# Sums of squares of the DeltaNet heads as two rounded products instead of one full-precision product

## What was changed

The squares are split in two fp32r parts: ScalarE copies them with rounding into an upper part, and VectorE subtracts that from the squares, which gives the rounded remainder. TensorE then multiplies ones (rounded once into `d_unit`) with both parts into the same PSUM bank. The parts lie in memory that other tiles of the phase leave free at that moment; the remainder takes the place of the squares.

```diff
+            d_unit = sb("d_unit", [P, P], f32r)
...
+        d_up = [at_up[:], eg_up[:]]
+        d_osq = d_kb[:].rearrange("p n c -> p (n c)")
...
 # ScalarE
+            def square_upper(h, j):
+
+                act.wait_ge(dn_sq, 2 * h + j + 1)
+                nc.scalar.activation(d_up[j], d_r[j][:], ACT.Copy).then_inc(dn_up, 1)
+
+            def output_upper(h, hf):
+
+                act.wait_ge(dn_osq, 2 * h + hf + 1)
+                nc.scalar.activation(kb_parts[:, half_of(1 - hf)], d_osq[:, half_of(hf)], ACT.Copy).then_inc(dn_up, 1)
+
             def silu(h, j):
...
                     nc.scalar.activation(d_r[j][:], d_x[j][:], ACT.Square).then_inc(dn_sq, 1)
+                    square_upper(h, j)
...
+            nc.scalar.activation(d_unit[:], ones[:], ACT.Copy).then_inc(dn_up, 1)
             for j in range(3):
                 silu(0, j)
+            for j in range(2):
+                square_upper(0, j)
             exp_ln_tables()
             beside()
             root_of(0, 0)
...
                         nc.scalar.activation(d_kb[:, 0:4, :].rearrange("p n c -> p (n c)"), z_bank[1][:], ACT.Square).then_inc(dn_osq, 1)
+                        output_upper(i, 0)
                         nc.scalar.activation(d_o[:, 0:HALF], z_bank[1][:], ACT.Copy)
                 act.wait_ge(dn_scan_mm, 16 * i + 16)
+                act.wait_ge(dn_prod[0], o_use(i))
                 nc.scalar.activation(d_kb[:, 4:8, :].rearrange("p n c -> p (n c)"), c_bank[:], ACT.Square).then_inc(dn_osq, 1)
+                output_upper(i, 1)
...
 # TensorE
-            def squares_sum(g, sq, use):
+            def squares_sum(g, upper, lower, use):
 
                 pe.wait_ge(dn_taken[g], use)
-                nc.tensor.matmul(d_bank[g][:], ones[:], sq[:, HALF * g:HALF * g + HALF], start=True, stop=True).then_inc(dn_prod[g], 1)
+                nc.tensor.matmul(d_bank[g][:], d_unit[:], upper, start=True, stop=False)
+                nc.tensor.matmul(d_bank[g][:], d_unit[:], lower, start=False, stop=True).then_inc(dn_prod[g], 1)
 
             for j in range(2):
                 beside()
-                pe.wait_ge(dn_sq, j + 1)
+                pe.wait_ge(dn_low, DLOW0 + j + 1)
                 for g in range(2):
-                    squares_sum(g, d_r[j], 1 + j)
+                    squares_sum(g, d_up[j][:, half_of(g)], r_low[j][:, half_of(g)], 1 + j)
...
 # VectorE
                 nc.vector.tensor_tensor(d_r[j][:], d_x[j][:], d_x[j][:], ALU.mult).then_inc(dn_sq, 1)
+
+            def square_lower(h, j):
+
+                dve.wait_ge(dn_up, DUP0 + 1 + low_count(h, j) - DLOW0)
+                nc.vector.tensor_tensor(r_low[j][:], d_r[j][:], d_up[j].bitcast(f32), ALU.subtract).then_inc(dn_low, 1)
+
+            def output_lower(h, hf):
+
+                dve.wait_ge(dn_up, DUP0 + 1 + out_count(h, hf) - DLOW0)
+                t = d_osq[:, half_of(hf)]
+                nc.vector.tensor_tensor(kb_parts[:, half_of(hf)], t, kb_parts[:, half_of(1 - hf)].bitcast(f32), ALU.subtract).then_inc(dn_low, 1)
+
+            for j in range(2):
+                square_lower(0, j)
...
                         if n == 1:
                             limited(i + 1)
+                            square_lower(i + 1, 0)
+                        if n == 2:
+                            square_lower(i + 1, 1)
...
+                    if n == 4:
+                        output_lower(i, 0)
                     beside()
                     beside()
+                output_lower(i, 1)
                 beside()
                 if nxt:
                     scale_q(i + 1)
```

More of the change, by code:

```diff
@@ L149, in hybrid_decoder_layer @@
             d_vn = sb("d_vn", [P, P])
-            sb("kept_attention", [P, 1944])
+            d_unit = sb("d_unit", [P, P], f32r)
+            sb("kept_attention", [P, 1816])
             d_in = [sb(f"d_in{s}", [P, 3 + S]) for s in range(3)]
@@ L153, in hybrid_decoder_layer @@
         d_X, d_B = d_gB, d_bB
+        scope[0] = ExitStack()
+        with scope[0]:
+            sb("kept_before_eg", [P, 6 * S])
+            eg_up = sb("eg_up", [P, S], f32r)
+            sb("kept_dt", [P, S])
+            at_up = sb("at_up", [P, S], f32r)
+            sb("kept_qk", [P, S])
+            kb_parts = sb("kb_parts", [P, S], f32r)
+            sb("kept_behind_kb", [P, 5 * S])
+            r_low = [sb(f"r_low{s}", [P, S], f32r) for s in range(2)]
+        d_up = [at_up[:], eg_up[:]]
+        d_osq = d_kb[:].rearrange("p n c -> p (n c)")
         d_o = d_T[:].rearrange("p n c -> p (n c)")
@@ L270, in hybrid_decoder_layer @@
         dn_loaded, dn_conv, dn_silu, dn_sq = sem("dn_loaded"), sem("dn_conv"), sem("dn_silu"), sem("dn_sq")
+        dn_up, DUP0, dn_low, DLOW0 = x_hi, 16, x_lo, 16
         dn_zsilu, dn_osq, dn_ks, dn_qs = (sem(n) for n in ("dn_zsilu", "dn_osq", "dn_ks", "dn_qs"))
@@ L589, in dn_use, with low_count, out_count @@
             return 2 + DN_USES * i + x + 1
+        def low_count(h, j):
+            return DLOW0 + 4 * h + j + 1 - (2 if h else 0)
+        def out_count(h, hf):
+            return DLOW0 + 2 + 4 * h + (2 if h < 3 else 0) + hf + 1
         def o_use(i):
@@ L1838, in _ @@
                         j = n // 2 - 1
-                        pe.wait_ge(dn_sq, 2 * i + 2 + j + 1)
+                        pe.wait_ge(dn_low, low_count(i + 1, j))
                         for g in range(2):
-                            squares_sum(g, d_r[j], dn_use(i, NDS + j))
+                            squares_sum(g, d_up[j][:, half_of(g)], r_low[j][:, half_of(g)], dn_use(i, NDS + j))
                     if n == 6:
-                        pe.wait_ge(dn_osq, 2 * i + 1)
-                        squares_sum(0, d_kb[:].rearrange("p n c -> p (n c)"), o_use(i))
+                        pe.wait_ge(dn_low, out_count(i, 0))
+                        squares_sum(0, kb_parts[:, half_of(1)], kb_parts[:, half_of(0)], o_use(i))
                     beside()
                 beside()
-                pe.wait_ge(dn_osq, 2 * i + 2)
-                squares_sum(1, d_kb[:].rearrange("p n c -> p (n c)"), o_use(i))
+                pe.wait_ge(dn_low, out_count(i, 1))
+                squares_sum(1, kb_parts[:, half_of(0)], kb_parts[:, half_of(1)], o_use(i))
             leave_phase(pe)
```

## The program it belongs to

```python
def l2_normalize(x):
    xf = x.astype(jnp.float32)
    return xf * lax.rsqrt(jnp.sum(xf * xf, axis=-1, keepdims=True) + NORM_EPS)
...
qkv = jax.nn.silu(causal_depthwise_conv(jnp.concatenate([b_q, b_k, b_v], axis=-1), conv_w[l]))
dq, dk_, dv_ = jnp.split(qkv, 3, axis=-1)
dq = l2_normalize(dq.reshape(bsz, s, DN_HEADS, DN_HEAD_DIM))
dk_ = l2_normalize(dk_.reshape(bsz, s, DN_HEADS, DN_HEAD_DIM))
...
o = gated_delta_rule(dq, dk_, dv_, beta, g).astype(x.dtype)
o = rms_norm(o, dn_norm_g[l]) * jax.nn.silu(b_z.reshape(bsz, s, DN_HEADS, DN_HEAD_DIM))
```

## Where the time went without the edit

| | before |
|---|---|
| time, median of 3 runs | 1884.52 us (1883.04 to 1884.91) |
| span of the profiled execution | 1883.8 us |
| TensorE (PE) busy | 1867.4 us, 99% |
| VectorE (DVE) busy | 1107.4 us, 59% |
| ScalarE (ACT) busy | 852.7 us, 45% |
| share of PE in the chain that ended last | 92% |
| 560 to 600 us: PE, DVE, ACT busy | 39.16, 23.55, 16.46 us |
| granted TensorE clock, 440 to 925 us | 1.00 |

### One profiled run, no edit

One profiled execution on the slowest core, in us unless ns is written; L12 is line 12 of the kernel. 1 busy time (PEld: TensorE's weight loads), 2 busy tenths in 40 slices (PEclk: granted clock), 3 DMA queues, 4 the chain that ended last, 5 costly groups with the idle time before them and its releaser, 6 DMA issues.

```text
span 1883.8 us, 25281 instructions
## 1 busy us (share of the span) xinstructions
PE 1867.4 (99%) x9542; PEld 1513.9 (80%) x9542; DVE 1107.4 (59%) x1621; ACT 852.7 (45%) x1399; POOL 83.5 (4%) x63
## 2 busy tenths in 40 slices
PE   9999999999999999999999999999999999999998
PEld 7887777777888888888788788888888888887786
DVE  6714565675535354341445655578778886666667
ACT  7324565555343353533334334456444355534452
POOL 0000000000212212031000000000000000000000
PEclk9999999999999999999999999999999999999999
DMA  5322221223222132121534444444365668787767
GB/s 194 109 101 102 73 85 67 97 103 118 77 101 90 45 121 70 68 90 69 198 107 169 137 138 145 164 169 165 126 216 176 221 213 275 246 264 243 255 212 252
DMA packets 113351, 276.45 MB, mean 147 GB/s; under 512 B 12432, under 2 KB 12496, under 8 KB 113232
## 3 DMA queue, kind: packets, MB, share of 16 engines
q1 hardware_dynamic: 110928, 270.66, 42.0%
q10 hardware_dynamic: 2304, 4.20, 0.6%
HBM read 196.14 MB, written 78.68 MB: 146 GB/s over the span
## 4 chain that ended last, share of the span: by engine, by line
PE 92%; DVE 3%; DMA 3%; issue 1%; ACT 0%; SPq 0%; DVEq 0%; ACTq 0%
PE gemm L378 11%; PE gemm L380 11%; PE gemm L379 11%; PE gemm L764 3%; PE gemm L765 3%; PE gemm L766 3%; PE z L1942 2%; PE z L1945 2%; PE z L1946 2%; PE dn L1808 2%; PE z L1707 2%; PE gemm L1899 2%; PE dn L1729 2%; PE gemm L1901 2%; PE gemm L1900 2%; PE dn L1813 2%
## 5 line engine op out<-in xcount | busy, mean ns | idle before, releaser
L378 PE MATMUL gemm<-act_hi,w_hi 128*128 128x512 f32 x832 | 352.4, 424 | 0.5 <-issue 0.5
L380 PE MATMUL gemm<-act_hi,w_lo 128*128 128x512 f32 x832 | 327.3, 393 | 0.0
L379 PE MATMUL gemm<-act_lo,w_hi 128*128 128x512 f32 x832 | 325.4, 391 | 0.0
L356 DVE TENSOR_TENSOR w_lo<-w_raw,w_hi 128x1024 fp32r<-128x1024 f32 x114 | 141.6, 1242 | 188.5 <-ACT w_hi L352 163.7
L380 PEld LDWEIGHTS gemm<-act_hi,w_lo 128*128 128x128 f32 x832 | 156.7, 188 | 35.3
L378 PEld LDWEIGHTS gemm<-act_hi,w_hi 128*128 128x128 f32 x832 | 157.5, 189 | 31.0 <-issue 6.7
L379 PEld LDWEIGHTS gemm<-act_lo,w_hi 128*128 128x128 f32 x832 | 157.8, 190 | 28.3 <-issue 3.3
L424 ACT ACTIVATE stage<-gemm,cols 128x512 f32<-128x512 f32 x104 | 71.6, 689 | 217.9 <-PE gemm L380 213.7
L352 ACT ACTIVATE w_hi<-w_raw 128x1024 fp32r<-128x1024 f32 x102 | 107.3, 1052 | 31.4 <-PE gemm L766 15.8
L2130 DVE TENSOR_TENSOR_SCAN a_P<-a_keep,a_P,a_floor 128x512 f32<-128x512 f32 (+3 forms) x96 | 94.0, 1008 | 37.8 <-ACT a_keep L1222 37.4
L2777 POOL TENSOR_TENSOR d_bB<-d_at,consts 128x512 f32<-128x512 f32 x48 | 66.8, 1411 | 785.3 <-DVE d_at L2269 624.0
(11 more groups left out here) (470 smaller groups left out, 4184.9 us busy)
## 6 DMA issues: line engine op xcount, KB each, us to landing
w_raw<-w_stream SPq DMA_DIRECT2D x142, 512.0 KB, 4.2
projections<-stage SPq DMA_DIRECT2D x60, 512.0 KB, 2.9
w_raw<-w_stream SPq DMA_DIRECT2D x112, 256.0 KB, 4.3
hidden_quarters<-mixed SPq DMA_DIRECT2D x92, 256.0 KB, 3.8
sum_x<-hidden_quarters SPq DMA_DIRECT2D x50, 256.0 KB, 4.0
gate<-projections SPq DMA_DIRECT2D x48, 256.0 KB, 2.7
f_t<-hidden_quarters SPq DMA_DIRECT2D x44, 256.0 KB, 4.3
d_in<-projections SPq DMA_DIRECT2D x12, 512.0 KB, 6.2
```

Source lines behind the costliest of these rows:

```text
L356: nc.vector.tensor_tensor(w_lo[s][:], w_raw[s][:].rearrange("p (k c) -> p k c", k=KT), w_hi[s][:].bitcast(f32), ALU.subtract).then_inc(lo_ ...
L378: nc.tensor.matmul(g_bank[hf][:], w_hi[s][:, k, :], a_hi[:, k, t], start=(k == 0), stop=False)
L379: nc.tensor.matmul(g_bank[hf][:], w_hi[s][:, k, :], a_lo[:, k, t], start=False, stop=False)
L380: last = nc.tensor.matmul(g_bank[hf][:], w_lo[s][:, k, :], a_hi[:, k, t], start=False, stop=(k == KT - 1))
```

## Expected

The prediction took TensorE, busy 99% of the span, to bound the kernel: 1884.5 - 9.6 (sums) + 2.8 (entry) + 0.8 (scans) = 1878.5 us. It stated 1878.4 us, range 1874.5 to 1882.0 us.

## On the chip

New time over old: 1.0025, so close to no change.

| | before | after |
|---|---|---|
| median of 13 runs each | 1882.69 us | 1888.21 us |
| ratio, 95% interval | | 1.0025 (1.0017 to 1.0034) |
| span of the profiled execution | 1883.8 us | 1886.1 us |
| TensorE busy | 1867.4 us | 1861.7 us |
| VectorE, ScalarE busy | 1107.4, 852.7 us | 1123.5, 865.1 us |

The kernel became slower, by about 4.7 us (0.25% of 1883). The forecast was 6 us faster, reckoned from 1884.5 us, the median of three runs; 13 runs put the kernel before at 1882.7 us.

What follows compares the result with a forecast made beforehand.

Steps and rivals of the forecast that it cites:

- The saving: In the 24 sums, two rounded products take 0.46 us instead of 0.86, saving 0.40 us a sum, 9.6 us.
- The idle time at the entry: At the phase's entry, the first sum can start only at about 465.5 us: 2.8 us of new idle time, once.
- The clock: Between 455 and 925 us, TensorE was taken at a granted clock of 1.00, with no term for slower products.
- The scans: In three scans, VectorE's wait and subtraction ahead of `d_vn` cost 0.2 to 0.3 us a head, 0.8 us in all.
- The outputs: The halves of o have over a microsecond to spare, so no cost was counted for them.
- The other side: VectorE's waits ahead of `d_vn` stall TensorE some 3 us in each of three scans, near 1887 us; chance 0.03.

## Looking back

### Why the prediction was wrong

**The main cause.** The change saved what it was meant to save, 0.39 us for each of the 24 sums. But the split into two parts takes ScalarE and VectorE time before TensorE can start a sum. This latency made TensorE, which has no slack of its own, stand still for 9.3 us more than before (4.4 at the entry of the DeltaNet phase, 4.9 in its scans), which is all that was saved. Behind the two longest pauses it worked at half its clock for another 4.4 and 3.6 us, which cost 3.6 us more. The forecast failed at these terms: it allowed 2.8 + 0.8 us for the pauses and nothing for the clock. The four sums at the phase's entry decided the sign: with only those four split, the kernel took 1887.45 us, 0.25% over the kernel before, which is the whole measured loss; with all the other sums split and these four as before, it took 1881.68 us, level (ratio 0.9997, 0.9988 to 1.0007).

- **The saving (right).** The prediction said 0.40 us for each of 24 sums, 9.6 us. Measured are 0.39 us a sum in the timelines. With two rounded products a sum and no split, the kernel was 7.3 us faster (ratio 0.9961, 0.9947 to 0.9975). Of the 2 us that are missing 1.3 us stand in the trace of head 0, where TensorE now waited for ScalarE; the rest is within the noise.
- **The idle time at the entry (right in kind, too small).** The prediction put it at 2.8 us by lining up ScalarE's SiLUs (the activation that yields q, k and v), its copy of the upper part and VectorE's subtraction from the trace of before. It came to 4.4 us more than before. The step that failed is the start of that line: the copy that rounds the matrix of ones was left out. It takes 0.3 us, but it stands ahead of the SiLUs' table load, which before ran hidden inside a wait, and so the SiLUs began at 461.88 us, not 460.31. With that copy moved to VectorE the SiLUs began at 460.56 us and the first sum came 1.3 us earlier; the time, 1886.29 us, doesn't by itself tell the two kernels apart.
- **The clock (missed).** The prediction took every product at its full speed, since the profile of before shows a granted clock of 1.00 here. Behind 4.46 us of idle time ten steps in a row took 4.43 us, nine of them 0.43 us for 0.23, which is 2.0 us too much. Behind 2.54 us in the scan of head 1 it was 1.6 us: the same stretch took 31.07 us in another run, in which the clock stayed up behind the same pause, and 32.63 us here. Together 3.6 us, nearly as much as the whole loss. No run changes the clock alone; but over all runs of the change the mean granted clock was 0.9960, and 0.9981 over those of the kernel before.
- **The scans (step failed).** The prediction allowed 0.8 us for three scans, from the idle time of 1 to 3 us that VectorE has ahead of its copies of `d_vn`, which every step of a scan needs. Such gaps stand in the scan of head 0 of the kernel before (1.53 and 2.73 us). The waits of TensorE for these copies grew from 0.8 to 5.7 us. VectorE's idle time was read as room for one more subtraction. But the subtraction can't start at will: it waits for ScalarE, which does two more 1.06 us copies. The longest wait, 2.54 us in the scan of head 1, came up where the trace of before had no gap at all: VectorE made a weight's lower part at 668.49 us, before the squares were even ready at 668.94. Once VectorE waits in its fixed order, what stands behind it (a 1.22 us weight split, then `d_vn`) waits too. In the scan of head 0 the wait grew by 1.0 us because ScalarE, busy with the added copies, was late with an inverse root; this way the prediction didn't have. With q and k of the scans unsplit and only the outputs split, these waits were 0.8 us again and the kernel was 2.1 us faster than before (ratio 0.9989, 0.9980 to 0.9998).
- **The outputs (right).** The prediction gave their splits over a microsecond to spare, and no wait of the scan came from them. The first product of head 2 waited 0.3 us for the inverse root of an output. It did so too with two products and no split, so the split isn't the cause. In the last scan, where only the outputs are split, TensorE waits for none of these copies.
- **The other side.** The strongest way to a slower kernel was put in the scans, 1887 us, with a chance of 0.03. The time came out at 1888.2 us, by another route: about half of the lost time at the entry (4.4 us of pause and 2.0 us of slow products), and the stalls of the three scans grew by about 1.0, 2.5 and 1.2 us, not by 3 us each. The pauses are latency put in front of an engine that is 99% busy; for such a change a chance of 0.03 was far too low.

The sum with the measured terms: -9.4 (24 x 0.39) + 4.4 (idle at the entry) + 4.9 (waits for `d_vn`, 5.7 - 0.8) + 0.3 (the wait for an output's inverse root) + 3.6 (clock) = +3.8 us; the timelines show +4.5 us, the runs +4.7 us. The remaining 0.7 us is not attributed.

Giving TensorE three more steps of weight product ahead of the first sum brought the idle time there to 2.41 us and no gain (1888.89 us): new waits of 0.9 to 1.9 us came up in the body of the heads, where that filler was missing, and the clock fell behind one of them. Such work hides a delay only if it isn't already hiding another.

What was not tried is moving the scans' subtractions behind the copies of `d_vn`, or to another engine; whether the 16 sums of q and k can be made to pay stays open.

### What to carry to other kernels

Where one engine is busy 99% of the time and the others half of it, price a change by the latency in front of the busy engine before its arithmetic: follow the other engines' fixed order instruction by instruction, small set-up copies and table loads included, and ask what each is waiting for. An idle gap of an in-order engine is room only for work whose inputs are there by then. Where the sums had time to spare, the rounded products paid, so such a rewrite is best judged site by site; and a pause of TensorE should be priced with the slow products that may follow it.

### What the runs showed of the hardware

- A float32 product of 512 columns with 128x128 ones held TensorE for 0.86 us in two recorded passes; two fp32r products of the same size took 0.47 us together.
- The granted clock fell to its lower level (1.2 of 2.4 GHz; the steps of a 512-column product go from 0.23 to 0.43 us) with idle times of 4.46, 2.84, 2.54 and 2.41 us, with two of 1.92 and 1.86 us in the run with more weight product ahead, and with one of 2.0 us near the end of the kernel before. It stayed up behind 1.86 us in the changed kernel (1.00 from 570 to 600 us), and behind 2.54 us in the run with the ones rounded by VectorE, at the same place of the program where it had fallen in the changed kernel. So for pauses of 1.9 to 2.5 us the length alone didn't decide it in these runs. The Trainium skill, "TensorE: Matmul & The Clock Gate", section "What's actually happening", says that the throttled state is the default and that activity releases it; the traces agree in so far as the clock came back while TensorE multiplied, after 3 to 4.5 us of slow products.
- ScalarE's table load took 1.28 us each time. The Trainium skill, "ScalarE: Activation LUTs", section "What ACT_TABLE_LOAD costs", gives about 1283 ns, and these traces agree. What decides its price is its place: in the kernel before it ran inside a wait and cost nothing, and a single 0.31 us copy in front of it brought it onto the chain that ends last, where the SiLUs began 1.57 us later.
